# MLP up pairs that accumulate in shared PSUM banks, weight sums formed in DRAM, low parts split between VectorE and GpSimd

### What is the reference?

```python
h = layer_norm(DEEPNORM_ALPHA * h + mixed @ w_out, ln1_g, ln1_b)
f = jnp.square(jax.nn.relu(h @ w_ff1)) @ w_ff2
h = layer_norm(DEEPNORM_ALPHA * h + f, ln2_g, ln2_b)
```

### What was edited?

The four sums of weight blocks of each pair's product are formed in DRAM, in a buffer of 24 tiles of 512 KB (six rounds, four sums, each for both pairs): during attention ScalarE's queue copies one summand there, and GpSimd's queue adds the other with an accumulating DMA, 24 times each, in order. In the rounds every block, raw or sum, is loaded by itself, 256 KB each, into two sets of seven or eight tiles. The signs of the products are chosen so that several products of a pair accumulate in the same PSUM bank: three banks for a pair, the two pairs on different ones. ScalarE copies three running sums out on the way and takes the relu of one quarter; VectorE makes three sums out of PSUM where it made seven. To this end one half of the normalised stream is negated in place once. VectorE forms the low parts of the up blocks (14 of a round's 22), GpSimd those of the down blocks. The number of matmuls and their shapes stay. The core of the diff:

```diff
+    block_sums = nc.dram_tensor("block_sums", (ROUNDS, 4, P, 2, PART), F32, kind="Internal").ap()
...
+        ITEMS_FF = 3 * ROUNDS + 1
+        SUMS = (1, 2, 4, 5)
+        def is_up(it):
+            return it % 3 < 2 and it < ITEMS_FF - 1
+        def item_of(i):
+            t, y = divmod(i, PARTS)
+            if i >= LAST_PART:
+                return 3 * ROUNDS, y
+            if y < 2 * PRODUCTS:
+                return 3 * t + y // PRODUCTS, y % PRODUCTS
+            return 3 * t + 2, y - 2 * PRODUCTS
+        def first_part(it):
+            return PARTS * (it // 3) + PRODUCTS * (it % 3)
+        def block_at(it, x):
+            if it % 2 == 0:
+                return (raw_a if x < 4 else raw_c)[:, x % 4, :]
+            return raw_b[:, x, :] if x < 4 else w_raw[:, (x - 4) // 2, PART * (x % 2):PART * (x % 2 + 1)]
+        def block_source(it, x):
             first, second = slice(0, PART), slice(PART, 2 * PART)
...
+            if is_up(it) and x in SUMS:
+                return block_sums[it // 3, SUMS.index(x), :, it % 3, :]
+            if is_up(it):
+                u = FF0 + 3 * FG + 2 * FG * (it // 3) + 2 * (it % 3)
+                j, half = {0: (0, first), 3: (0, second), 6: (1, second)}[x]
+            else:
+                u = FF0 + 3 * FG + 2 * FG * (it // 3) + (FG if it < ITEMS_FF - 1 else 0)
+                j, half = x // 2, (first, second)[x % 2]
+            return weights[u + j][:, half]
+        def block_sem(it, x):
+            pages = 2 * PAGES if it % 2 else PAGES * (K_SLOT.count(x) + (x < 2))
+            used = sum(1 for k in range(it % 2, it, 2) if x < 7 or not is_up(k))
+            return block_loaded[it % 2][x], 16 * (pages + used + 1)
+        ADD_ORDER = (0, 2, 1, 3)
+        def sum_start(t, j):
+            return round_blocks(t, (1, 0, 0, 0)[j], (0, 0, 0, 1)[j])
+        def sum_addend(t, j):
+            if j in (1, 3):
+                return block_sums[t, {1: 0, 3: 1}[j]]
+            return round_blocks(t, 1, {0: 1, 2: 0}[j])
+        def round_blocks(t, unit, half):
+            u = FF0 + 3 * FG + 2 * FG * t + unit
+            return weights[u:u + 3:2, :, PART * half:PART * (half + 1)].rearrange("u p c -> p u c")
+        def by_dve(i):
+            return is_up(item_of(i)[0])
+        def lo_count(i):
+            return (part_lo_dve if by_dve(i) else part_lo), sum(by_dve(k) == by_dve(i) for k in range(i + 1))
+        def up_bank(n, x):
+            banks = ((s_bank[0][:, 0:EVEN], s_bank[1][:, 0:EVEN], t_bank[:, 0:EVEN]),
+                     (o_bank[:, 0:EVEN], acc[:, 2, 0:EVEN], acc[:, 3, 0:EVEN]))[n % 2]
+            return banks[(0, 1, 0, 2, 0, 1, 0)[x]]
...
+            def load_block(it, x):
+                sp.dma_start(block_at(it, x), block_source(it, x)).then_inc(block_loaded[it % 2][x], 16)
             def rounds():
...
+                sp.wait_ge(norm1_lo, 2 * KT + 3)
+                for x in range(4, 7):
+                    load_block(0, x)
+                for x in range(4):
+                    load_block(1, x)
+                sp.wait_ge(lo_done, FF0 + 3 * FG - 1)
+                for x in (4, 5):
+                    load_block(1, x)
+                sp.wait_ge(lo_done, FF0 + 3 * FG)
+                load_block(1, 6)
+                for it in range(2, ITEMS_FF):
+                    if is_up(it) and it % 3 == 0:
+                        sp.wait_ge(sum_added, 16 * 4 * (it // 3 + 1))
+                    for x in range(7 if is_up(it) else 8):
+                        sp.wait_ge(*lo_count(first_part(it - 2) + min(x, 6)))
+                        load_block(it, x)
...
+            def add_sum(n):
+                if n >= 4 * ROUNDS:
+                    return
+                t, j = n // 4, ADD_ORDER[n % 4]
+                pool.wait_ge(sum_copied, 16 * (n + 1))
+                if n:
+                    pool.wait_ge(sum_added, 16 * n)
+                pool.dma_start(block_sums[t, j], sum_addend(t, j), accum_op=ALU.add, max_dma_last_dim=8192).then_inc(sum_added, 16)
+            added = 0
             for u in range(4, IN_UNITS + RING):
                 lo_part(u % RING, u % STAGE, u)
+                if 5 <= u < 21:
+                    for _ in range(2 if u % 2 else 1):
+                        add_sum(added)
+                        added += 1
                 if u in (10, 12):
...
...
+                    it, x = item_of(i)
+                    if not by_dve(i):
+                        hi, lo = part_at(i)
+                        src = block_at(it, x)
+                        pool.wait_ge(part_hi, i + 1)
+                        for a in range(0, PART, 2 * P):
+                            cols = slice(a, a + 2 * P)
+                            op = pool.tensor_tensor(lo[:, cols], src[:, cols], hi[:, cols].bitcast(F32), ALU.subtract)
+                        op.then_inc(part_lo, 1)
             mlp(pool, segment, rounds)
             pool.wait_ge(ln2_loaded, 32)
-            pool.wait_ge(part_lo, ALL_PARTS)
+            pool.wait_ge(*lo_count(ALL_PARTS - 2))
+            pool.wait_ge(*lo_count(ALL_PARTS - 1))
...
+            def copy_sum(n):
+                if n >= 4 * ROUNDS:
+                    return
+                t, j = n // 4, ADD_ORDER[n % 4]
+                if n:
+                    act.wait_ge(sum_copied, 16 * n)
+                act.dma_start(block_sums[t, j], sum_start(t, j)).then_inc(sum_copied, 16)
...
+                if n % 3 != 1:
+                    copy_sum(2 + n // 3 * 2 + (n % 3) // 2)
...
+                    for part in (h_hi, h_lo):
+                        act.activation(part[:, KT // 2:KT, RIGHT], part[:, KT // 2:KT, RIGHT].bitcast(F32), ACT.Copy,
+                                       scale=-1.0).then_inc(norm1_hi, 1)
...
...
+                            act.wait_ge(up_added, 3 * (n - 1))
+                        for x in range(PRODUCTS):
+                            act.wait_ge(half_done, HALF0 + STEPS * t + PRODUCTS * p + x + 1)
+                            if x < 3:
+                                act.activation(kept[:, p, x, :], up_bank(n, x), ACT.Copy).then_inc(up_kept, 1)
+                            if x == 6:
+                                act.wait_ge(hid_lo_done, FG * STRASSEN + 2 * n)
+                                act.activation(hid[:, 1, LEFT], up_bank(n, x), ACT.Relu, scale=-1.0).then_inc(up_kept, 1)
+                            if p == 1 and x == 0:
                                 hidden_high(n - 1)
-                            part_high(PARTS * t + PRODUCTS * p + q + len(W_AT))
+                            part_high(PARTS * t + PRODUCTS * p + x + len(W_AT))
                     for j in range(FG):
                         if j == 1:
...
                             t_rest(2, t_sum2, t_hi[:, 2, :, :], t_lo[:, 2, :, :])
...
                         if m == 3:
                             t_rest(3, t_sum0, h_hi[:, 0:KT // 2, RIGHT], h_lo[:, 0:KT // 2, RIGHT])
-                        if m == 6:
-                            s_sums(1)
-                            s_more(1)
+                        if m >= 3:
+                            for i in ((0, 1), (2, 3), (4, 5), (6,), (7,))[m - 3]:
+                                part_rest(i)
...
+            def part_rest(i):
+                if i >= ALL_PARTS or not by_dve(i):
+                    return
+                hi, lo = part_at(i)
+                dve.wait_ge(part_hi, i + 1)
+                dve.tensor_tensor(lo, block_at(*item_of(i)), hi.bitcast(F32), ALU.subtract).then_inc(part_lo_dve, 1)
+            def hidden_rest(n, j):
                 t, p = divmod(n, 2)
...
+                m = FG * ((STRASSEN + t) % 2) + 2 * p + j
+                dve.wait_ge(hid_hi_done, FG * STRASSEN + 2 * n + j + 1)
+                dve.tensor_tensor(m_lo[:, m, :], hid[:, j, :], m_hi[:, m, :].bitcast(F32),
+                                  ALU.subtract).then_inc(hid_lo_done, 1)
+            def square(n, j):
+                dve.scalar_tensor_tensor(hid[:, j, :], hid[:, j, :], 0.0, hid[:, j, :], ALU.max,
+                                         ALU.mult).then_inc(hid_squared, 1)
             def rounds():
                 for t in range(ROUNDS):
                     for p in range(2):
                         n = 2 * t + p
...
+                        step = HALF0 + STEPS * t + PRODUCTS * p
+                        k1, k5, k2 = (kept[:, p, r, :] for r in range(3))
+                        for x in range(PRODUCTS):
+                            if x in (1, 2) and p:
+                                hidden_rest(n - 1, x - 1)
+                            if x == 3:
+                                dve.wait_ge(half_done, step + 4)
+                                dve.wait_ge(up_kept, 4 * n + 3)
+                                dve.wait_ge(hid_lo_done, FG * STRASSEN + 2 * n)
+                                dve.tensor_tensor(hid[:, 0, LEFT], up_bank(n, x), k1, ALU.add).then_inc(up_added, 1)
+                            if x == 4:
```

(149 more changed lines are left out.)

64 lines of the change are left out of this document (15 added, 49 removed).

### What does the profiler show before the change?

How to read it: one execution, slowest core, us unless ns; L and a number is a source line. 1 busy time by engine, 2 the same in 40 slices (tenths; PEclk the granted TensorE clock), 3 DMA queues, 4 the chain that set the end, 5 groups by cost and what they waited for, 6 DMA issues and landing times.

```text
span 675.0 us, 14063 instructions
## 1 busy us (share of the span) xinstructions
PE 665.1 (99%) x5515; PEld 641.0 (95%) x5515; DVE 428.8 (64%) x798; ACT 321.7 (48%) x640; POOL 409.4 (61%) x502
## 2 busy tenths in 40 slices
PE   8999999999999999999999999999999999999996
PEld 5999999999998689999999999999999999999995
DVE  7746656576663745769986674754937747546246
ACT  6767665777665523546444423325234243252122
POOL 4555233343364325314879987958959779688417
PEclk9999999999999999999999999999999999999998
DMA  6353231232439833311421412412214125125003
GB/s 237 116 181 108 90 95 50 77 103 79 141 104 322 290 101 123 94 33 45 175 94 63 134 62 75 170 65 96 93 63 156 38 73 174 63 95 157 1 1 133
DMA packets 34007, 73.66 MB, mean 109 GB/s; under 512 B 3989, under 2 KB 19381, under 8 KB 33943
## 3 DMA queue, kind: packets, MB, share of 16 engines
q1 hardware_dynamic: 26822, 68.88, 30.9%
q10 hardware_dynamic: 6864, 3.90, 2.0%
q0 software_dynamic: 256, 0.00, 0.0%
HBM read 67.16 MB, written 5.60 MB: 108 GB/s over the span
## 4 chain that ended last, share of the span: by engine, by line
PE 90%; DVE 3%; DMA 2%; ACT 2%; POOL 1%; issue 1%; SPq 0%; ACTq 0%; DVEq 0%
PE acc L1958 26%; PE acc L2357 21%; PE acc L2327 7%; PE s_bank L2386 3%; PE s_bank L2385 3%; PE s_bank L2384 3%; PE o_bank L2068 2%; PE acc L2386 2%; PE acc L2385 2%; PE acc L2384 2%; PE acc L2345 1%; PE acc L2344 1%; PE acc L2346 1%; DMA w_raw<-weights 1%; PE t_bank L2054 1%
## 5 line engine op out<-in xcount | busy, mean ns | idle before, releaser
L755 POOL TENSOR_TENSOR w_lo<-w_raw,w_hi 128x256 fp32r<-128x256 f32 x144 | 123.4, 889 | 153.9 <-ACT w_hi L862 153.9
L835 POOL TENSOR_TENSOR w_lo<-w_raw,w_hi 128x256 fp32r<-128x256 f32 x142 | 119.1, 874 | 33.0 <-ACT w_hi L1238 33.0
L1958 PE MATMUL acc<-h_hi,w_hi 128*128 128x288 f32 (+1 forms) x416 | 128.8, 310 | 0.9 <-DVE h_lo L1332 0.4
L1958 PE MATMUL acc<-h_lo,w_hi 128*128 128x288 f32 (+1 forms) x416 | 119.7, 288 | 0.0
L1958 PE MATMUL acc<-h_hi,w_lo 128*128 128x288 f32 (+1 forms) x416 | 119.6, 288 | 0.0
L1238 ACT ACTIVATE w_hi<-w_raw 128x512 fp32r<-128x512 f32 x71 | 43.9, 629 | 84.7 <-PE acc L2357 54.6
L1958 PEld LDWEIGHTS acc<-h_hi,w_hi 128*128 128x128 f32 x416 | 78.7, 189 | 3.2 <-DVE h_lo L1332 1.6
L2357 PE MATMUL acc<-m_hi,w_hi 128*128 128x256 f32 (+1 forms) x384 | 79.1, 287 | 0.0
L2357 PE MATMUL acc<-m_hi,w_lo 128*128 128x256 f32 (+1 forms) x384 | 79.1, 287 | 0.0
L2357 PE MATMUL acc<-m_lo,w_hi 128*128 128x256 f32 (+1 forms) x384 | 79.0, 287 | 0.0
L1958 PEld LDWEIGHTS acc<-h_lo,w_hi 128*128 128x128 f32 x416 | 78.7, 189 | 0.3
(11 more groups left out here) (398 smaller groups left out, 1858.8 us busy)
## 6 DMA issues: line engine op xcount, KB each, us to landing
w_raw<-weights SPq DMA_DIRECT2D x94, 512.0 KB, 3.5
k_t<-cache_k_a SPq DMA_DIRECT2D x16, 192.0 KB, 3.7
k_t<-cache_k_b SPq DMA_DIRECT2D x16, 192.0 KB, 3.9
v_pg<-cache_v_a SPq DMA_DIRECT2D x8, 192.0 KB, 4.0
v_pg<-cache_v_b SPq DMA_DIRECT2D x8, 192.0 KB, 4.3
k_t<-cache_v_b SPq DMA_DIRECT2D x8, 192.0 KB, 4.5
y_prompt<-y_n SPq DMA_DIRECT2D x6, 256.0 KB, 2.2
xin<-x_prompt SPq DMA_DIRECT2D x4, 256.0 KB, 3.7
```

The source lines that it names most:

```text
L755: op = pool.tensor_tensor(w_lo[:, slot, part], w_raw[:, stage, part], w_hi[:, slot, part].bitcast(F32), ALU.subtract)
L835: op = pool.tensor_tensor(lo[:, cols], src[:, cols], hi[:, cols].bitcast(F32), ALU.subtract)
L1958: mm = pe.matmul(out, w[:, slot, cols(k)], x[:, ks[k], halves(hf)], start=(fresh and k == 0 and pas == 0), stop=last)
```

### What were the times without the change?

| what | before |
|---|---|
| time, median of 3 | 676.64 us |
| profiled execution: span | 675.0 us |
| TensorE busy | 665.1 us (99%), 5515 matmuls |
| VectorE busy | 428.8 us (64%) |
| ScalarE busy | 321.7 us (48%) |
| GpSimd busy | 409.4 us (61%) |
| DMA moved | 73.66 MB, mean 109 GB/s |
| mean granted TensorE clock | 0.997 of full speed |

### What happened to the run time?

The kernel now needs 5.7% more time.

The changed kernel takes 715.79 us (median of four runs, 710.23 to 719.2) against 677.0 us of the kernel before beside it: 1.0569 times as long, interval 1.0523 to 1.0616. The forecast was 677.4 us, unchanged, with a range up to 684 us.

A forecast was written before the change was run, and what follows sets the result against it. TensorE was taken to bound both rounds and attention; 676.6 us plus 0.6 for shared banks and 0.2 for the transfers in attention gave 677.4 us, range 675.4 to 684, with no change beyond 0.2%.

The forecast's parts named there:

- TensorE sets the time in the rounds: Rounds: TensorE busy 40.00 of 40 us, all 360 matmuls kept, so relieving GpSimd of 14 of 22 blocks gains zero.
- VectorE's load stays near 24 of 40 us: Rounds: VectorE loses sums worth 14.6 us per round and gets 14 low parts, about 13.4 us.
- 0.6 us for the shared banks: Rounds: products wait for evictions in shared banks, VectorE tightest in a round's first pair; 0.1 us a round allowed.
- the copies and adds lie beside TensorE and GpSimd's waits mostly hide: Attention: 24 copies and 24 adds run beside full TensorE, adds mostly one unit apart; 0.2 us allowed in total.
- the adds' total (84 to 168 us): Attention: 24 adds cost 84 us at a 512 KB load's 3.5 us, 168 us at twice that.
- 153.9 us of idle time of GpSimd: Attention: GpSimd's idle time, against which the total time of the 24 adds was set.
- The weight ring of four units: Attention: the ring is four units deep and adds mostly one unit apart, so GpSimd's waits should mostly hide.
- ScalarE's wait may push a softmax step now and then: Attention: ScalarE's wait for the copy before may delay softmax steps occasionally, within the 0.2 us allowed in total.
- The strongest way to the slower side: Attention: transfers near 10 us make 240 us, exceeding GpSimd's idle 153.9 us; kernel at 684 us or above; slower 0.40 overall.

The follow-up runs named there:

- the adds three deep: Against the kernel with the adds alone: adds go onto three tiles in turn, GpSimd waiting only for the add three before; 686.68 us, ratio 1.0140.

### Why was the prediction wrong?

The main cause of the measured outcome: GpSimd and ScalarE, whose low and high parts and softmax steps attention needs in time, each waited in program order for their own previous DRAM transfer before they issued the next. In the trace of the changed kernel GpSimd stood 97.3 us before adds, and ScalarE 30.4 us before copies (between 40 and 220 us). With the same 48 transfers, but waits only for the transfer three before, dependent sums moved apart and the adds issued two weight units later, the kernel took 678.49 us instead of 715.79 us.

The steps, as they were put:

- That TensorE sets the time in the rounds, so that GpSimd's relief gains nothing, was right. With the sums' transfers left out the kernel took 676.21 us against 676.67 us, though GpSimd's busy time in a 40 us stretch of the rounds had fallen from 31.28 to 14.89 us.
- That VectorE's load stays near 24 of 40 us, with 0.6 us for the shared banks, was right in the load (23.60 us) and too high in the price. TensorE had no wait for VectorE in the rounds, and the run without the transfers shows no cost.
- That the copies and adds lie beside TensorE and GpSimd's waits mostly hide, for 0.2 us, is the step that failed; measured, they cost 38.8 us. It set the adds' total (84 to 168 us) against 153.9 us of idle time of GpSimd and found room. The total was about right: by the medians 12 x 6.9 + 12 x 5.6 = 150 us. The room was misread. The 153.9 us are GpSimd's idle time over all the low parts before the rounds; the 24 adds are issued behind the low parts of 16 of those units, which in the kernel before lie between 42.0 and 170.4 us. GpSimd idles 74.2 us there. From its timeline, the low parts of the first and the last of these units, and below them its waits between 42.1 and 170.3 us:

```profile
39.21 2.81 POOL L755 TENSOR_TENSOR w_lo<-w_raw,w_hi 128x256 fp32r<-128x256 f32 x4 [0.17 <-ACT w_hi L862]
...
166.72 3.63 POOL L755 TENSOR_TENSOR w_lo<-w_raw,w_hi 128x256 fp32r<-128x256 f32 x4 [3.96 <-ACT w_hi L862]
```

```profile
POOL w_lo L755 <- ACT w_hi L862: 74.2, 15, 8.0
```

That leaves 128.3 / 23 = 5.6 us from one add to the next. Issued only when the one before has landed, an add took 7.2 us a step in a run that kept the adds and left out 23 of the 24 copies. Its last add went out at 208.16 us, 38 us later than that schedule allows; some of the delay was caught up, and the run cost 25.2 us more than the kernel before. In the changed kernel a step took 7.3 us (first issue at 43.39 us, last at 212.10 us), and between the two GpSimd waited for nothing but these transfers. An add that is waited for ahead of the next low part makes that low part late by as much. The weight ring of four units was named as the slack, but the raw buffers are only two: each late low part held a load back, and ScalarE waited for that load, with the softmax steps behind it, 28.5 us in the run with the adds.

- That ScalarE's wait may push a softmax step now and then named the mechanism and mis-sized it. With the adds left out and the copies kept the kernel took 10.3 us more. A copy took 4.1 us there and 6.3 us in the change, while ScalarE came to its next copy one or two softmax steps later, some 3.5 us each in the trace of before.
- The strongest way to the slower side, that transfers near 10 us would overflow GpSimd's idle time and end at 684 us or above, had the right place and the wrong measure. The adds took 5.6 to 6.9 us and the loss was 39 us; in the kernel whose waits are for the transfer three before they took 8.9 to 10.1 us and the loss was 1.7 us. The landing time alone says little; it counts where an engine with other work waits for one transfer after another.
- The range ended at 684 us because the overflow was reckoned against the 153.9 us, about twice the idle time of the stretch in which the adds go out, and not as the delay of the engine behind which attention's next steps queue.

What stays open: the changed kernel loses 13.6 us more than the run with the adds alone (38.8 against 25.2). How these divide between its slightly longer steps, ScalarE's waits for copies and the long VectorE operations told of below was not measured; in the run with the adds alone those operations are not on the chain of waits (the work that ended last, followed back) while the adds go out, in the changed kernel some are (one of 2.58 us at 129.30 us). The deep waits, the new order and the later issue were tried together in the kernel with all transfers, so their shares are not known, nor is the reason of the 1.7 us that are left.

### What carries over to other kernels?

Idle time of an engine is not a pool that waits may be drawn from: ask where in its program order the wait stands, and which work the engine does next. For transfers issued one after another, compare the time of one step with the time between two issues in the stretch where they go out; here it was 7.2 against 5.6 us. A background transfer issued from a busy engine's queue should not be waited for just before the next one: in this kernel three in flight, each on a semaphore of its own, with sums that depend on one another put apart, brought back all but 1.7 us. When a buffer's release hangs on that engine too, count the shallowest buffer, here two, and not the deepest ring.

### What did the runs show of the hardware that was not expected?

VectorE operations that take 0.4 to 0.8 us in the median grew to 2 to 4 us beside GpSimd, where it had issued an accumulating transfer and went straight on to the work that had piled up behind it. In the run that kept the adds and left out 23 of the 24 copies, from the timelines of VectorE, GpSimd and TensorE (start us, us, operation, idle before):

```profile
123.04 4.28 DVE L1490 TENSOR_SCALAR prob<-prob,rinv 128x384 f32<-128x384 f32 x1
```

```profile
122.67 1.05 POOL L838 DMA_DIRECT2D block_sums<-weights  x1 [2.48 <-DMA block_sums<-weights]
123.26 1.14 POOL L851 CAST sb_r<-s_rows 128x576 fp32r<-128x576 f32 x1
123.88 3.22 POOL L790 TENSOR_TENSOR w_lo<-w_raw,w_hi 128x256 fp32r<-128x256 f32 x4
```

```profile
127.38 0.90 PE L2104 MATMUL t_bank<-cst,prob 128*128 128x128 f32 x3 [3.72 <-DVE prob L1490]
...
129.60 0.44 PE L2008 MATMUL acc<-h_lo,w_hi 128*128 128x288 f32 x1
129.84 0.44 PE L2008 MATMUL acc<-h_hi,w_lo 128*128 128x288 f32 x1
```

The operation began while GpSimd issued the add and ended at 127.3 us, 0.2 us after GpSimd's run of a cast and four subtractions, and TensorE waited 3.72 us for it. All eight VectorE operations above 2 us in the changed kernel between 40 and 240 us stand beside such a run; the kernel before has none above 2 us there. In the runs where GpSimd hardly waited for adds, the longest operation on the queries' low parts was 1.56 us (0.85 in the kernel before). What brings it on is not shown: with the adds three deep, four subtractions right behind an add's issue, at 45.95 us, left a VectorE operation beside them at 0.42 us. The Trainium skill's page "SBUF — State Buffer", section "SBUF: two separate sides", says that VectorE, in an operation of a two-port mode or with two inputs in SBUF, and GpSimd share a port pair as an exclusive lock, held for a whole instruction by the one that starts first. The trace fits a block of one by the other, but it outlasted one GpSimd instruction: five ran within those 4.28 us.

The last lines show the second surprise: after that wait TensorE's matmuls of 288 columns started every 0.24 us, where they start every 0.13 us at the full granted clock, until 133.0 us. That is the lower of its two levels, 1.2 for 2.4 GHz. In the changed kernel, too, the clock is below full in the four stretches in which TensorE stood idle 5.0 to 6.7 us of 40 (0.91 to 0.96), and full in the next, with 0.7 us of idle time. By the estimate above the 23.4 us of waits brought up to 10.4 us of missing clock with them.

A transfer within DRAM of 512 KB took 4.1 us as a plain copy with no adds beside it and 6.4 us as an accumulating one with no copies beside it, against 3.5 us for a load of that size into SBUF. The Trainium skill's page "DMA: Bandwidth & Descriptors", section "Anatomy of one DMA — SWDGE (gpsimd) path", fits 2.0 us and the bytes at 436 GB/s to a transfer issued from GpSimd, by which 512 KB would be an estimated 3.2 us; the accumulating ones here took twice that.
